# Reordered turns between the stages of a two-layer trunk: rounding before squaring, column sums inside a product, a two-unit opening of the middle stage, an early one-element silu

**Trace summary.** One profiled execution on the slowest core, in us unless ns is written; L12 is line 12 of the kernel. 1 busy time (PEld: TensorE's weight loads), 2 busy tenths in 40 slices (PEclk: granted clock), 3 DMA queues, 4 the chain that ended last, 5 costly groups with the idle time before them and its releaser, 6 DMA issues.

```text
span 2493.6 us, 41665 instructions
## 1 busy us (share of the span) xinstructions
PE 2413.0 (97%) x18493; PEld 2340.8 (94%) x18493; DVE 1438.2 (58%) x2330; ACT 669.0 (27%) x918; POOL 230.6 (9%) x242
## 2 busy tenths in 40 slices
PE   7999999899999999999999999999999999999998
PEld 2999999898899899999989999998889998999997
DVE  2786885553743578673368778736455446333333
ACT  2321122432422331122242112224342224212222
POOL 1110110100100211000011101011010002000001
PEclk9999999999999999999999999999999999999999
DMA  8455553321223255543245455432113322323322
GB/s 259 140 168 155 173 171 93 90 65 42 81 77 85 86 157 163 171 130 87 73 127 168 149 167 179 130 102 68 42 51 91 94 81 81 94 73 99 97 63 70
DMA packets 401153, 279.95 MB, mean 112 GB/s; under 512 B 10090, under 2 KB 379218, under 8 KB 400846
## 3 DMA queue, kind: packets, MB, share of 16 engines
q1 hardware_dynamic: 379027, 204.73, 28.7%
q0 software_dynamic: 18432, 67.12, 8.3%
q10 hardware_dynamic: 3515, 5.45, 0.6%
HBM read 273.86 MB, written 3.40 MB: 111 GB/s over the span
## 4 chain that ended last, share of the span: by engine, by line
PE 88%; DVE 6%; ACT 3%; issue 1%; DMA 1%; SPq 0%; POOL 0%; ACTq 0%; DVEq 0%
PE acc L499 80%; PE acc L825 4%; ACT h_hi L924 1%; DVE tmp L1313 1%; PE acc L524 1%; ACT w_hi L895 1%; DVE w_lo L1224 1%; DVE rstd L1306 1%; DVE rstd L1574 1%; PE ps_sum L704 1%; DMA ada_raw<-in_w_ada 1%; ACT tmp L930 0%; DVE q L1587 0%; PE ps_sum L730 0%; PE ps_mod L568 0%
## 5 line engine op out<-in xcount | busy, mean ns | idle before, releaser
L499 PE MATMUL acc<-h_hi,w_hi 128*128 128x272 f32 x3648 | 1055.1, 289 | 6.2 <-DVE w_lo L1224 5.9
L499 PE MATMUL acc<-h_lo,w_hi 128*128 128x272 f32 x3648 | 1051.6, 288 | 0.0
L499 PE MATMUL acc<-h_hi,w_lo 128*128 128x272 f32 x3648 | 1050.4, 288 | 0.0
L499 PEld LDWEIGHTS acc<-h_hi,w_hi 128*128 128x128 f32 x3648 | 688.1, 189 | 8.5 <-DVE w_lo L1224 6.7
L499 PEld LDWEIGHTS acc<-h_lo,w_hi 128*128 128x128 f32 x3648 | 687.7, 189 | 0.4
L499 PEld LDWEIGHTS acc<-h_hi,w_lo 128*128 128x128 f32 x3648 | 686.4, 188 | 0.0
L1224 DVE TENSOR_TENSOR w_lo<-raw,w_hi 128x2048 fp32r<-128x2048 f32 (+2 forms) x218 | 423.5, 1943 | 277.9 <-ACT w_hi L895 276.8
L895 ACT ACTIVATE w_hi<-raw 128x2048 fp32r<-128x2048 f32 (+2 forms) x224 | 368.1, 1643 | 330.0 <-PE acc L499 216.4
L499 PE MATMUL acc<-u_lo,w_hi 128*128 128x272 f32 x1408 | 406.7, 289 | 0.0
L499 PE MATMUL acc<-u_hi,w_hi 128*128 128x272 f32 x1408 | 405.8, 288 | 0.0
L499 PE MATMUL acc<-u_hi,w_lo 128*128 128x272 f32 x1408 | 405.7, 288 | 0.0
(11 more groups left out here) (189 smaller groups left out, 2428.9 us busy)
## 6 DMA issues: line engine op xcount, KB each, us to landing
raw<-in_w_up SPq DMA_DIRECT2D x176, 512.0 KB, 5.1
ada_raw<-in_w_ada POOLq DMA_DIRECT2D x128, 512.0 KB, 3.9
raw<-in_w_in SPq DMA_DIRECT2D x72, 512.0 KB, 4.5
raw<-in_w_down SPq DMA_DIRECT2D x64, 384.0 KB, 4.2
raw<-in_w_down SPq DMA_DIRECT2D x64, 320.0 KB, 3.4
raw<-in_w_o SPq DMA_DIRECT2D x32, 256.0 KB, 2.9
ada_raw<-in_w_ada SPq DMA_DIRECT2D x10, 512.0 KB, 6.6
raw<-in_w_pool_out SPq DMA_DIRECT2D x16, 256.0 KB, 2.7
```

What stands on the lines that cost most here:

```text
L499: last = mm(out, ws(a, kk), xs(b, kk), start=(kk == 0 and n == 0), stop=(kk == nk - 1 and n == 2))
```

**Old kernel.**

| what | before |
|---|---|
| median of three runs | 2492.58 us (2492.13 to 2494.51) |
| profiled execution | 2495.67 us, span 2493.6 us |
| TensorE matmul busy | 2413.0 us (97%), 18493 instructions |
| VectorE busy | 1438.2 us (58%) |
| ScalarE busy | 669.0 us (27%) |
| GpSimd busy | 230.6 us (9%) |
| mean granted TensorE clock | 0.987 of full speed |
| chain that ended last | TensorE 88%, VectorE 6%, ScalarE 3%, issue 1%, DMA 1% |

**Computes.**

```python
def layer(x, c, start, pool_buf, ret_state, w_ada, b_ada, norm_g, w_up1, ...):
    mod = (jax.nn.silu(c) @ w_ada + b_ada).reshape(B, N_MOD, 1, D)
    h = rmsnorm(x, norm_g[0]) * (1 + mod[:, 1]) + mod[:, 0]
    x = x + 0.5 * mod[:, 2] * swiglu(h, w_up1, w_down1)
    h = rmsnorm(x, norm_g[1]) * (1 + mod[:, 4]) + mod[:, 3]
    z = h @ w_in                      # pool, q, k, v, retention gate, branch gates
    ...                               # pooling branch; rope on q and k; retention; group norm
    x = x + mod[:, 5] * (merged @ w_o)
    h = rmsnorm(x, norm_g[2]) * (1 + mod[:, 7]) + mod[:, 6]
    x = x + 0.5 * mod[:, 8] * swiglu(h, w_up2, w_down2)
    return x, new_buf, new_state.astype(ret_state.dtype)
```

**Change tried.** There are four parts. In the second half of a feed-forward stage that is not the last, ScalarE rounds the next weight tile before it squares block 6 of x, and no longer after. The column sums of the turn are issued inside the second-half product of the last block, ahead of its steps 2, 3 and 6, and no longer ahead of that product. The middle stage opens as a feed-forward stage does, with the first halves of the first pool unit and of the first q and k unit and then their second halves; the rotary step uses `acted` as its scratch and no longer `tmp`, and the turn into the middle stage splits the second weight tile between the two halves of h. A silu of one element is issued after the root of the second half in the turns into the feed-forward stages.

```diff
-MID = (("pool", 0), ("w", 0), ("qk", 0), ("tail", 0), ("w", 1), ("win", 0), ("qk", 1), ...
+MID = (("open", 0), ("tail", 0), ("w", 1), ("win", 0), ("qk", 1), ...
...
-            def product(out, ws, xs, nk, ready=None):
+            def product(out, ws, xs, nk, ready=None, inside={}):
                 for kk in range(nk):
+                    if kk in inside:
+                        inside[kk]()
...
+            def open_stage():
+                begin_unit()
+                unit_half(0, 0, 0, follow=True)
+                pe.wait_ge(second_begun, seconds.at(1))
+                seconds.step()
+                unit_half(1, 0, 1, second=True)
+                unit_half(0, 1, 0, follow=True)
...
                             last = product(acc[:, 2 * (n % 2) + hf, 0:HT], lambda a, kk: w[a][:, kk, :],
                                            parts(u_hi, u_lo, hf), HK,
-                                           u_first + hf if n == 0 else None)
+                                           u_first + hf if n == 0 else None,
+                                           {2: lambda: column_sum(0, 0), 3: lambda: column_sum(1, 0),
+                                            6: lambda: column_sum(0, 1, again=True)}
+                                           if half and n == KD - 1 and hf else {})
                             if half and n == KD - 1 and hf == 0:
                                 done(1, last)
-                                column_sum(0, 0, 1)
-                                column_sum(1, 0)
...
             def middle():                                   # TensorE
-                    if (kind, n) == MID[0]:
-                        begin_unit()
-                        seconds.step()
-                        unit_half(slot, 0, 0, follow=True)
-                        unit_half(slot, 1, 1, follow=True)
+                    if kind == "open":
+                        open_stage()
+                        pf_full = 0, pair0.at(1)
+                        unit_half(1, 1, 1)
...
             def turn(s, first=False):                       # ScalarE
                     round_h(s, q)
-                    if q == 5 and s != 1 and not first:
+                    if q == 5 and not first:
                         split(1)
                 if not first:
                     norm_root(1)
+                if s != 1:
+                    act.activation(warm[:, 0:1], eps, ACT.Silu)
...
                     for n in range(KD - half):              # ScalarE, feed-forward
+                        if half and n == KD - 2 and not last_stage:
+                            wait_group(0)
+                            split(0, SLOT)
+                            square(n, (acc_free[0], pair0.at(1)))
+                            continue
                         down_steps(n, n % 2, half == 1)
...
+                    if kind == "open":                      # ScalarE, middle
+                        for later in range(KD, 2 * KD):
+                            round_h(1, later)
+                            if later == KD + 2:
+                                act.wait_ge(halo_ready, pf_t.at(1))
+                                pool_half(0, 0)
+                        swap(0, 1)
+                        pool_half(1, 0)
+                        split(0)
+                        swap(1, 1)
...
+                    if kind == "open":                      # VectorE, middle
+                        halo(0)
+                        make_h(1, 1)
+                        pair0.step(2)
+                        if layer == 0:
+                            dve.wait_ge(const_in, 16)
+                        rope(0, 0, 1)
+                        split(0)
+                        rope(0, 1, 1)
...
-                if s != 1 and before is not None:           # VectorE, turn
+                if before is not None:
                     split_second()
```

More of the change, by code:

```diff
@@ L61 @@
 FIRST_RING = 5
-MID = (("pool", 0), ("w", 0), ("qk", 0), ("tail", 0), ("w", 1), ("win", 0), ("qk", 1), ("sc", 0), ("w", 0), ("win", 1),
+MID = (("open", 0), ("tail", 0), ("w", 1), ("win", 0), ("qk", 1), ("sc", 0), ("w", 0), ("win", 1),
        ("v", 0), ("val", 0), ("sc", 1), ("w", 1), ("qk", 2), ("state", 0), ("val", 1), ("w", 0), ("pool", 1), ("sc", 2),
@@ L78 @@
 SLOTS = {}
-for step_ in MID:
+for step_ in (("pool", 0), ("qk", 0)) + MID:
     if step_[0] in ("qk", "v", "pool", "map", "g"):
@@ L144, in trunk_kernel @@
         prod = sb("prod", [2, 2, HT])
+        warm = sb("warm", [64])
         with ExitStack() as st:
@@ L359, in layer_loads @@
                     slot = SLOTS.get((kind, n))
-                    if kind == "qk":
+                    if kind == "open":
+                        blocks(0, w_in, layer, C_POOL, C_POOL + P)
+                        blocks(1, w_in, layer, C_Q, C_K)
+                    elif kind == "qk":
                         blocks(slot, w_in, layer, C_Q + n * P, C_K + n * P)
@@ L595, in turn_rows, with column_sum @@
                 last.then_inc(rows_turned, 1)
-            def column_sum(part, *hfs):
+            def column_sum(part, *hfs, again=False):
                 src = (sq_sum, square_of(KD - 1))[part]
-                if part == 0:
+                if again:
+                    pass
+                elif part == 0:
                     added.step(KD - 2)
@@ L642, in ffn @@
                         if half == 0 and n == 0:
-                            begin_unit()
-                            unit_half(0, 0, 0, follow=True)
-                            pe.wait_ge(second_begun, seconds.at(1))
-                            seconds.step()
-                            unit_half(1, 0, 1, second=True)
-                            unit_half(0, 1, 0, follow=True)
+                            open_stage()
                             unit_half(1, 1, 1)
@@ L744, in middle @@
                     if kind == "pool":
-                        pf_full = pair1.at(1)
+                        pf_full = 1, pair1.at(1)
                     elif kind == "tail":
                         tails.step()
-                        pe.wait_ge(acc_free[1], pf_full)
+                        pe.wait_ge(acc_free[pf_full[0]], pf_full[1])
                         pe.wait_ge(masked_ok, mask_t.at())
@@ L1052, in inner, with swap, pool_half @@
                         group_step(*INNER[kind, n])
-                for kind, n in MID:
+                def swap(hf, p):
+                    wait_group(p)
+                    z = acted[:, hf, :, :]
+                    act.activation(z[64:128], acc[0:64, 2 * p:2 * p + 2, 0:HT], ACT.Copy)
+                    act.activation(z[0:64], acc[64:128, 2 * p:2 * p + 2, 0:HT], ACT.Copy).then_inc(swapped, 1)
+                def pool_half(hf, p):
+                    wait_group(p)
+                    if hf == 0:
+                        act.activation(pf[:, :, HALO:HALO + HT], pair_banks(p), ACT.Copy).then_inc(acc_free[p], 1)
+                    else:
+                        act.activation(pf[:, :, HALO + HT:HALO + TP], acc[:, 2 * p:2 * p + 2, 0:TP - HT], ACT.Copy)
+                        act.activation(pf[:, :, S0:PW], acc[:, 2 * p:2 * p + 2, TP - HT:HT], ACT.Copy)\
+                            .then_inc(acc_free[p], 1)
+                for kind, n in MID:
+                    if kind == "open":
[8 more added lines that the diff above has]
+                        swap(1, 1)
                     if kind == "w":
@@ L1058, in middle @@
                         for hf in range(2):
[L1059 to L1063, removed]
+                            swap(hf, hf)
                             if hf == 0:
@@ L1076, in middle @@
                         for hf in range(2):
-                            wait_group(hf)
+                            pool_half(hf, hf)
                             if hf == 0:
-                                act.activation(pf[:, :, HALO:HALO + HT], pair_banks(0), ACT.Copy)\
-                                    .then_inc(acc_free[0], 1)
                                 inner(kind, n)
[L1082 to L1085, removed]
                     elif kind == "tail":
@@ L1161, in _ @@
                 turn(1)
[L1162 to L1165, removed]
                 middle()
@@ L1521, in middle, with rope, halo @@
             def middle(layer):
-                for kind, n in MID:
+                def rope(n, hf, p):
+                    swap_t.step()
+                    dve.wait_ge(swapped, swap_t.at())
+                    z = acted[:, hf, :, :]
+                    for a, (dst, scale) in enumerate(((q, 1.0), (k, DK ** -0.5))):
+                        step(dve.scalar_tensor_tensor(dst[:, n, cols(hf)], acc[:, 2 * p + a, 0:HT], scale,
+                                                      cos[:, cols(hf)], ALU.mult, ALU.mult))
+                        step(dve.scalar_tensor_tensor(z[:, a], z[:, a], scale, sin[:, cols(hf)],
+                                                      ALU.mult, ALU.mult))
+                    settled()
```

(21 more changed lines are left out.)

**Estimate beforehand.** The prediction took TensorE, busy 97% of the span, as the bound, with gains only at the turns: 7 (feed-forward ends) + 1 (program end) + 9 (middle openings) + 3 (silu) = 20 us of 2492.6, so 2473 us, range 2465 to 2482.

**Effect.** New time over old: 0.9947, so faster.

The changed kernel takes 2479.82 us (median of five runs, 2474.56 to 2482.41) against 2492.58 us; the ratio is 0.9947, 95% interval 0.9931 to 0.9964, so 9 to 17 us were saved. The profiled execution was the fastest of the five, 2474.56 us, with a span of 2472.7 us; its span is 20.9 us shorter than the one shown for before, and that overstates the change: its first reciprocal already comes 2.3 us earlier (43.5 and 45.8 us), ahead of which the change touches nothing.

What follows compares the result with a forecast made beforehand.

Steps and rivals of the forecast that it cites:

- the opening of the middle stage: Middle-stage opening, 39 us against 33 us in the feed-forward order; less 1.5 us for the rotary step, 4.5 us twice, 9 us.
- The loss that the prediction feared: Middle stage: rotary step holds TensorE, VectorE late for the scores too, all gains eaten, about 2497 us; chance of slower 0.02.
- the end of the feed-forward stage: Turns ending feed-forward stages: earlier subtraction about 1.8 us, column sums about 0.6 us more; three turns about 7 us.
- sums inside the product: Last product of a feed-forward stage: column sums inside it remove TensorE's wait before the 1.27 us sum, about 0.6 us.
- The silu: Four feed-forward openings: one-element silu moves the 1.28 us load into ScalarE's wait; about 4 us, say 3 us.
- The end of the program: End of the last feed-forward stage, which has no next weights: about 1 us gained.
- That spared clock alone made the gain: Experiments' rival: turns and their spared clock bring the gain; opening alone 2 to 4 us, other parts ratio near 0.995.

**Why the prediction was right, and which of its terms were not.**

The kernel became 12.8 us faster (0.53%), on the side that was forecast and inside the predicted range, but only 2.2 us inside its upper edge: the forecast was 20 us. **The main cause is the opening of the middle stage**: kept alone on the kernel before, it saved 8.2 us (ratio 0.9967, 0.9956 to 0.9979). The three other parts without it saved 5.7 us (0.9977, 0.9968 to 0.9987). The two intervals overlap, but the kernel with the opening alone was 2.8 us faster than the one with the other parts alone in the same job (medians of seven and nine runs).

- **The opening was sized rightly.** The prediction took 4.5 us for each of two middle stages, from the feed-forward openings that already had this order, less 1.5 us for a rotary step that frees its bank late. That puts the end of four half units 34.5 us after the turn's first reciprocal. The changed kernel takes 33.8 us where the clock was whole and 35.1 us where it fell; with the old opening and all other parts it takes 38.1 and 38.6 us, 4.3 to 4.8 us more than at the whole clock. With either opening TensorE waits for the last block of the second half of h (0.61 us with the old one, 0.46 us with the new one). It is through with it 25.8 us after the reciprocal with the old one (26.5 us at its second turn, where the clock fell once more) and 25.7 us with the new one. The old opening then has two half units left, 12.3 us; the new one has one left, 6.3 us, behind the rotary step, for which TensorE waits 1.9 and 1.8 us because ScalarE begins it only after it has rounded the last block. The loss that the prediction feared, VectorE late for the scores too, did not show: the rest of the middle stage took 346.8 us in layer 1 before and after. The chains of the kernel with the old opening and the other parts, and of the changed kernel's second middle turn (start us, us, what; the reciprocals start at 458.13 and 1661.60):

```profile
482.88 1.01 PE acc L527 x6
483.89 0.04 issue
483.93 12.26 PE acc L502 x96
```

```profile
1688.70 0.36 DVE k L1567
1689.06 0.04 issue
1689.10 6.27 PE acc L505 x48
```

- **The step that failed is the end of the feed-forward stage: 7 us foreseen, 1.9 us found there at the whole clock** (2.9 us between the two profiles, with the clock that fell in two of the three turns before). The reasoning was that VectorE subtracts the weights earlier, so the update of x no longer stands behind it (1.8 us per turn), and that sums inside the product spare another 0.6 us. The update did come earlier: 0.07 us after the end of the product's first half, 1.74 us before. But the interval to the first reciprocal fell only from 4.17 us, where the clock was whole, to 3.53 us, 0.64 us per turn. The subtraction moved onto GpSimd's last addition of squares, which went from 1.37 to 2.91 us, and the column sum now waited for that. With the subtraction moved behind the update the addition took 1.36 us again and the interval 2.66 us: the collision took back 0.87 us at each of three turns, and without it 1.5 us of the 1.8 us would have been there. In the Trainium skill, page "SBUF — State Buffer", section "Who interferes with whom", VectorE and GpSimd share a pair of ports, a VectorE instruction with two inputs in SBUF contends there with a GpSimd instruction that reads SBUF, and the order of issue decides which of them is blocked. The trace agrees: the addition began at 453.96, inside the subtraction of 453.37 to 455.66 that took its usual 2.29 us, and ended at 456.87, 1.2 us after that, near the 1.37 us that it takes alone.
- **The sums inside the product were worth nothing on the chain.** The prediction gave them 0.6 us per turn, from the wait ahead of a sum of 1.27 us. Put back ahead of the product, beside the same late addition of GpSimd, they left the reciprocal 0.07 us later and the openings as they were. The 1.27 us were a single sum at a granted clock of 0.51, after TensorE had waited 2.25 us; at the two other turns the same sum took 0.93 and 0.72 us. A turn read once had been taken for three.
- **A gain that the prediction did not name fills part of this.** In the kernel before TensorE was still in the last product when the first block of h was ready: the opening began 4.40 and 4.73 us after the reciprocal, and 3.78 us with the three other parts on the old opening. The middle turns became 0.9 and 2.0 us shorter by those parts alone, the larger one partly by clock (0.89 granted in that turn before). The clock is part of why that product ended late. In the two traces with the old order at the ends of the feed-forward stages, TensorE waited 1.9 to 2.3 us there for the last square, and at four of the six turns its granted clock fell to half (1.2 GHz) within about 1 us of the end of that wait: the product's second half ended 9.2 to 9.6 us after its first, against 7.6 and 7.7 us where the clock stayed. At the twelve turns of the four traces with rounding before squaring, it did not fall, and the second half ended after 5.5 to 7.1 us.
- **The silu was half of what was foreseen.** The 1.28 us table load did move into the wait for the second reciprocal, but each of three feed-forward openings became only 0.55 us shorter (33.3 to 32.7 us), 1.7 us in all where 3 us were taken. The silu's result was there 1.4 us earlier, counted from the start of the second half's scaling, but VectorE, busy in its own order, began the product that needs it only 0.55 us earlier. It had stood idle for the silu no longer than 0.49 us in the kernel before, so the rest of the load's 1.28 us was not there to be won (timeline of the kernel before):

```profile
877.75 0.44 DVE L1414 TENSOR_TENSOR prod<-acted,acc 128x272 f32<-128x272 f32 x1 [0.49 <-ACT acted L986]
```

  In the first opening of the program the change can't be told from the clock: 41.5 and 42.3 us without it, 39.8 to 42.0 us with it.
- **The end of the program gave nothing that can be seen**: from the last product's first half to the end 23.5 and 23.6 us with the old sums and old order, 23.2 to 24.1 us in the four kernels with rounding before squaring, with the granted clock between 0.78 and 0.86 there. One microsecond had been foreseen.

By these intervals, 8.6 us for the opening (4.3 twice), 1.9 us at the feed-forward ends, 1.9 us at the middle turns (0.9 twice) and 1.7 us for the silu make 14 us; 12.8 us were measured, with 9 to 17 us in the interval. Half of the new middle openings are 1.4 us longer by the clock; that is not in this sum, nor is what the old order lost by it. That spared clock alone made the gain did not hold: among runs with the same mean granted clock both parts still save about 7 us. At 0.989 six runs of the kernel before average 2490.0 us and three with the opening alone 2483.0 us; at 0.988 eight runs average 2491.9 us and three with the other parts alone 2484.6 us. What stays open is how much of the scatter of single runs, up to 8 us for the same program, is the clock.

**What to carry to other kernels.**

An opening that needs a tensor in two halves should have work that needs the first half alone ready for the time in which the second is made; such a gain can be sized well from another stage of the same kernel that already has that order. Before an instruction of VectorE is moved earlier, look at what GpSimd does in the place to which it moves: here the column sum waited for a result of GpSimd, and that kept 0.87 us per turn back. A cost that is read at one turn should be read at all turns first: here the granted clock of TensorE had fallen to half at that one, 1.27 us against 0.72 us. Before a delay is counted from the chain, look how long the engine behind it stood idle: the load of 1.28 us held VectorE for 0.49 us.

**What the runs showed of the hardware that was not expected.**

Beside VectorE's subtraction of two tiles in SBUF GpSimd's addition of two tiles took 2.91 us, and 1.36 us alone, while the subtraction took 2.29 us in both cases. It is not always GpSimd that loses: in the changed kernel's feed-forward opening VectorE's copy of `u_hi` took 0.84 us beside a GpSimd subtraction that had begun 0.09 us earlier, and 0.30 us in the kernel before, where none ran at that time. There the GpSimd subtraction came a little later and beside the next four scalings, which took 1.68 us against 1.17 us in the changed kernel: VectorE lost about half a microsecond in both. The two lines of the changed kernel's timeline:

```profile
865.88 0.77 POOL L416 TENSOR_TENSOR h_lo<-tmp,h_hi 128x272 fp32r<-128x272 f32 x1 [0.88 <-ACT tmp L942]
865.97 0.84 DVE L1245 CAST u_hi<-prod 128x272 fp32r<-128x272 f32 x1
```

The same turn with the same instructions took 33.8 us at a granted clock of 1.00 and 35.1 us at 0.95, where the clock had fallen as TensorE came out of a wait of 1.9 us, and single runs of the changed kernel lay up to 8 us apart, as much as the largest part of the change brings.
